# Fourteen experts cast beforehand in place of ten, with casts in four stages, rows cleared four per run, and two sets of gathered weights

**Profiler page.** One profiled execution on the slowest core, in us unless ns is written; L12 is line 12 of the kernel. 1 busy time (PEld: TensorE's weight loads), 2 busy tenths in 40 slices (PEclk: granted clock), 3 DMA queues, 4 the chain that ended last, 5 costly groups with the idle time before them and its releaser, 6 DMA issues.

```text
span 1753.7 us, 32264 instructions; the slowest of 8 cores (1714.8 to 1753.7 us)
## 1 busy us (share of the span) xinstructions
PE 1149.3 (66%) x9987; PEld 741.3 (42%) x10108; DVE 815.8 (47%) x1766; ACT 642.9 (37%) x1539; POOL 631.5 (36%) x713
## 2 busy tenths in 40 slices
PE   1778996997658564835971178678678679678600
PEld 1345553554335442614650155445445446345400
DVE  1335775674356365961435033333334235234357
ACT  1455674665359894851430011111111111111123
POOL 2224554562235232311325544344344335344100
PEclk9898999999855797967975599888889889889855
DMA  9796888689764998059653467978998989899688
GB/s 198 132 145 151 155 160 147 141 163 155 117 197 141 223 191 186 25 104 208 170 166 134 160 117 187 200 169 190 202 189 185 210 165 214 215 162 216 244 253 322
DMA packets 130658, 307.38 MB, mean 175 GB/s; under 512 B 37717, under 2 KB 78805, under 8 KB 115196
## 3 DMA queue, kind: packets, MB, share of 16 engines
q0 software_dynamic: 54592, 166.28, 50.1%
q1 hardware_dynamic: 75900, 139.02, 28.0%
HBM read 533.48 MB, written 133.39 MB: 380 GB/s over the span
## 4 chain that ended last, share of the span: by engine, by line
PE 37%; DMA 32%; issue 8%; SPq 7%; ACT 5%; DVE 5%; POOL 3%; POOLq 1%; ACTq 0%; DVEq 0%
DMA arena<-ewu,arena 17%; PE p_pf L454 8%; PE p_pf L1725 8%; SPq L1111 6%; DMA KS<-arena 5%; PE p_pf L1713 5%; DMA H<-arena 4%; DMA out<-arena 3%; DMA arena<-w_in 3%; PE p_pf L474 3%; PE p_pf L1737 2%; PE p_pf L1765 1%; PE p_pf L492 1%; POOLq L326 1%; PE p_pb L1309 1%
## 5 line engine op out<-in xcount | busy, mean ns | idle before, releaser
L454 PE MATMUL p_pf<-arena 128*128 128x512 bf16 x976 | 230.3, 384 | 15.5 <-DMA arena<-w_in 11.0
L1725 PE MATMUL p_pf<-arena 128*128 128x512 bf16 x450 | 135.3, 467 | 134.9 <-DMA arena<-ewu,arena 131.3
L1713 PE MATMUL p_pf<-arena 128*128 128x192 bf16 x2048 | 175.2, 247 | 0.0
L1713 PEld LDWEIGHTS p_pf<-arena 128*128 128x128 bf16 x2048 | 170.6, 98 | 7.8 <-issue 0.4
L454 PEld LDWEIGHTS p_pf<-arena 128*128 128x128 bf16 x1024 | 97.5, 99 | 117.6 <-issue 16.6
L1725 PEld LDWEIGHTS p_pf<-arena 128*128 128x128 bf16 x480 | 54.0, 116 | 208.3 <-issue 179.4
L1190 ACT ACTIVATE arena<-p_pf,arena 128x512 bf16<-128x512 f32 x192 | 123.2, 729 | 36.1 <-PE p_pf L1139 35.3
L1889 DVE TENSOR_TENSOR arena<-arena,p_pf 128x512 bf16<-128x512 f32 x30 | 20.6, 687 | 247.7 <-PE p_pf L1725 247.7
L1802 ACT ACTIVATE arena<-p_pf 128x192 f32<-128x192 f32 x128 | 40.6, 330 | 213.6 <-PE p_pf L1713 201.2
L1166 PE MATMUL p_pb<-arena 128*64 128x128 bf16 (+1 forms) x1280 | 66.5, 244 | 61.2 <-DVE arena L1210 21.1
L1210 POOL TENSOR_TENSOR arena<-arena 128x512 bf16<-128x512 bf16 x48 | 56.3, 1172 | 122.0 <-ACT arena L1190 122.0
(11 more groups left out here) (261 smaller groups left out, 2649.1 us busy)
## 6 DMA issues: line engine op xcount, KB each, us to landing
arena<-xw SPq DMA_DIRECT2D x48, 512.0 KB, 5.7
arena<-ewg POOLq DMA_DIRECT2D x22, 1024.0 KB
arena<-ewu POOLq DMA_DIRECT2D x22, 1024.0 KB
arena<-ewd POOLq DMA_DIRECT2D x22, 1024.0 KB
XB<-arena SPq DMA_DIRECT2D x78, 258.0 KB, 12.1
arena<-YT SPq DMA_DIRECT2D x16, 1024.0 KB, 11.7
WGS<-ewg POOLq DMA_DIRECT2D x10, 1024.0 KB, 12.0
WUS<-ewu POOLq DMA_DIRECT2D x10, 1024.0 KB, 11.2
```

The lines of the kernel that those rows point to most:

```text
L454: ins = e.matmul(t[:, 0:c1 - c0], lhsT=xnT[i % 2][:, c, :], rhs=win[:, c, c0:c1], start=(c == 0), stop=(c == 7))
L1713: ins = e.matmul(pf[u % 3][:, t * 256:t * 256 + CAP], lhsT=w[:, c, fc * 128:(fc + 1) * 128], rhs=xT[ex % 2][:, c, :], start=(c == 0), stop ...
L1725: ins = e.matmul(pf[u % 3][:, :], lhsT=xTo[:, c, :], rhs=w[:, c, :], start=(c == 0), stop=(c == 7))
```

**Old kernel.**

| | before |
|---|---|
| time, median of 3 runs | 1739.62 us (1734.86 to 1743.62) |
| the profiled execution's own time | 1755.37 us |
| its span in the profile (slowest core, core 4) | 1753.7 us |
| spans of the eight cores | 1714.8 to 1753.7 us |
| PE / DVE / ACT / POOL busy | 66% / 47% / 37% / 36% |
| DMA moved | 307.38 MB, mean 175 GB/s |
| queue of GpSimd (q0): bytes, share of 16 engines | 166.28 MB, 50.1% |
| queue of SyncE (q1): bytes, share of 16 engines | 139.02 MB, 28.0% |
| chain that ended last | PE 37%, DMA 32%, issue 8%, SyncE's queue 7% |

**Computes.**

```python
u = rmsnorm(h); proj = u @ w_in                    # 1024 -> 3104 columns
mixed = concat(gla_both_directions(proj), dilated_attention(proj))   # 512 + 512
h = h + mixed @ w_out
u = rmsnorm(h)
g = argmax(u @ wg + bg)                            # 1 of 4 groups
top2 of the 8 experts of that group, softmax weights
# each token goes to 2 of 32 experts
y = (silu(x @ w_gate[e]) * (x @ w_up[e])) @ w_down[e]   # 1024 -> 512 -> 1024
h = h + sum of the two weighted y
return rmsnorm(h)
```

**Modification.**

- PRE has 14 experts in place of 10, so 42 casts of 1 MB (written) in place of 30. In A 22 of them are issued, in G 7, in B 9 (by GpSimd, between its masks), in C 4. C waits for the first 38 before it loads experts 0 and 1.
- XB is cleared by 20 stores of up to 512 rows, four neighbouring rows from each partition, in place of 78 stores of 128 rows; they are issued in three parts around the value loads.
- The overflow weights have two sets of tiles in place of one, and are gathered two experts ahead, ahead of the load of the expert four further on. One set is cleared by VectorE, one by GpSimd.
- w_in is laid out by the host so that each column group is one contiguous run per partition; its band and triangle constants come after it.
- The constants of the start are cut to those that A needs, the others are loaded in A; the last norm's vector and all tiles of H2 for stage F are loaded near the end of M.

The diff, cut to its core:

```diff
-    PRE = (3, 6, 9, 12, 15, 18, 21, 24, 27, 30)
+    PRE = (3, 5, 7, 9, 12, 14, 16, 18, 21, 23, 25, 27, 29, 31)
+    CAST_A = (5, 7, 8, 9, 10, 11, 12, 13, 14, 15, 16, 17, 18, 19, 20, 21, 22, 23, 25, 27, 29, 31)
+    CAST_G = (1, 3, 5, 7, 9, 11, 13)
+    CAST_B = (2, 7, 12, 17, 22, 27, 32, 37, 42)
+    CAST_C = (3, 6, 10, 13)
...
-        OVW = W0 - 2 * 6144
+        OVW = W0 - 3 * 6144
+        for i in range(2):
+            wgo.append(sb("wgo%d" % i, [128, 8, 512], BF16))
+            wuo.append(sb("wuo%d" % i, [128, 8, 512], BF16))
+            wdo.append(sb("wdo%d" % i, [128, 4, D], BF16))
...
         def sp_const(e):
-            for i in range(3):
-                sp_x(e, i)
+            sp_x(e, 0)
+            e.dma_start(out=n1bc, in_=vecs[0:1, :].partition_broadcast(128)).then_inc(c_n1, 16)
+            sp_x(e, 1)
...
-            w_v = w_in.rearrange("(c p) n -> p c n", p=128)
-            for c0, c1 in ((1536, 1568), (256, 512), (512, 1024)):
-                e.dma_start(out=win[:, :, c0:c1], in_=w_v[:, :, c0:c1]).then_inc(c_win, 16)
+                e.dma_start(out=wtile[c0].rearrange("p c n -> p (c n)"), in_=w_in[:, o:o + 8 * (c1 - c0)]).then_inc(done, 16)
...
         def pe_A(e):
-            e.wait_ge(c_sp, C_SP)
-            e.wait_ge(c_pool, 48)
-            e.wait_ge(c_dve, 1)
+            e.wait_ge(c_pool, 16)
...
         def pool_A(e):
-                if 4 <= n < NTW:
-                    cast(e, 3 * len(PRE) * (n - 4) // (NTW - 4), 3 * len(PRE) * (n - 3) // (NTW - 4))
+                if n in CAST_A:
+                    cast(e, CAST_A.index(n), c_pre)
...
+        def empty_rows(e, k0, k1):
+            for k in range(k0, k1):
+                n = min(4, (NROW - 512 * k) // 128)
+                e.dma_start(out=XB[512 * k:512 * k + 128 * n, :].rearrange("(p a) c -> p (a c)", a=n),
+                            in_=zx[:, 0:n * (XW // 2)]).then_inc(c_zero, 16)
         def sp_B(e):
-            for blk in range(NROW // 128):
-                e.dma_start(out=XB[blk * 128:(blk + 1) * 128, :], in_=zx).then_inc(c_zero, 16)
+            empty_rows(e, 0, 6)
             for u in range(16, 24):
                 if u == 20:
+                    empty_rows(e, 6, 12)
...
+            empty_rows(e, 12, NZ)
...
         def pool_B(e):
                 if by_pool(idx):
+                    if idx // 4 in CAST_B:
+                        cast(e, NCG + CAST_B.index(idx // 4), c_pre)
                     mask(e, idx, pl_mk)
...
         def pool_C(e, bound):
-            e.wait_ge(c_pre, 16 * 3 * len(PRE))
+            e.wait_ge(c_pre, 16 * NCB)
             for io in range(NTO):
+                if io in CAST_C:
+                    cast(e, NCB + CAST_C.index(io), c_prec)
...
         def pool_M(...):
             gather_rows(0)
-            gather_gu(0)
-            gather_d(0)
             gather_rows(1)
+            gather_w(0)
+            gather_w(1)
             for ex in range(NEXP):
-                if has_ov(ex + 1):
-                    e.wait_ge(p_gu, 2 * GU0[ex + 1] - 2 * min(ex + 1, NOV))
-                    gather_gu(ex + 1)
                 e.wait_ge(p_dn, DN0[ex + 1])
-                if has_ov(ex + 1):
-                    gather_d(ex + 1)
                 if has_ov(ex + 2):
+                    gather_w(ex + 2)
                     e.wait_ge(p_tx, TX["to", ex][0] + 1)
                     gather_rows(ex + 2)
                 if ex + NBUF < NEXP:
                     load_expert(e, ex + NBUF)
```

More of the change, by code:

```diff
@@ L138, in build_program @@
         ME = AR.off
+        cm = sb("cm", [128, 4, 128])
+        trib = sb("trib", [128, 256], BF16)
+        rvec = sb("rvec", [128, 170])
+        idx1 = sb("idx1", [128, NTO], I32)
+        idx2 = sb("idx2", [128, NTO], I32)
         n2bc = sb("n2bc", [128, D])
@@ L158, in build_program @@
         M1 = AR.off
-        win = sb("win", [128, 8, INW], BF16)
+        wtile = {c0: sb("win%d" % c0, [128, 8, c1 - c0], BF16) for c0, c1 in WIN_COLS}
         xt = [sb("xt%d" % i, [128, D]) for i in range(3)]
@@ L219, in build_program @@
         mgA = sb("mgA", [128, 8, 4, 128], BF16)
+        oms = [sb("oms%d" % i, [128, 4]) for i in range(2)]
+        nm2 = sb("nm2", [128, 2])
+        m2 = sb("m2", [2, 2])
+        m1 = sb("m1", [1, 4])
+        VX = AR.off
         mixb = [sb("mixb%d" % i, [128, 512], BF16) for i in range(3)]
-        oms = [sb("oms%d" % i, [128, 4]) for i in range(2)]
-        VX = AR.off
+        AR.off = VX
+        zxf = sb("zxf", [128, 4, XW // 2])
+        zx = zxf.rearrange("p a b -> p (a b)").bitcast(I32)
         AR.off = MC + 512
@@ L279, in build_program @@
             wdb.append(sb("wdb%d" % i, [128, 4, D], BF16))
-        OVW = W0 - 2 * 6144
-        assert OVW >= ROUT
+        OVW = W0 - 3 * 6144
+        assert W0 - 2 * 6144 >= ROUT and OVW >= ME2 + NTO * (XW // 2)
+        wgo, wuo, wdo = [], [], []
         AR.off = OVW
-        wgo = sb("wgo", [128, 8, 512], BF16)
-        wuo = sb("wuo", [128, 8, 512], BF16)
-        wdo = sb("wdo", [128, 4, D], BF16)
+        for i in range(2):
+            wgo.append(sb("wgo%d" % i, [128, 8, 512], BF16))
+            wuo.append(sb("wuo%d" % i, [128, 8, 512], BF16))
+            wdo.append(sb("wdo%d" % i, [128, 4, D], BF16))
         AR.off = ME
@@ L300, in build_program @@
         ysc = [sb("ysc%d" % i, [128, 512]) for i in range(NYB)]
-        yso = [sb("yso%d" % i, [128, D]) for i in range(NYB)]
+        yso = [sb("yso%d" % i, [128, D]) for i in range(2)]
         yix = [sb("yix%d" % i, [128, 2], I32) for i in range(NYB)]
@@ L305, in build_program @@
         wto = [sb("wto%d" % i, [128, 2]) for i in range(2)]
-        HL0 = OVW - 3 * D
-        assert AR.off <= HL0
+        assert AR.off <= OVW
         NF = 5
-        AR.off = HL0
-        hl = [sb("hl%d" % i, [128, D]) for i in range(9)]
+        AR.off = OVW
+        hl = [sb("hl%d" % i, [128, D]) for i in range(12)]
         AR.off = W0
-        hl += [sb("hl%d" % i, [128, D]) for i in range(9, NTO)]
+        hl += [sb("hl%d" % i, [128, D]) for i in range(12, NTO)]
+        fnbc = sb("fnbc", [128, D])
         junk3 = sb("junk3", [128, D], BF16)
@@ L337, in sp_const @@
             e.dma_start(out=cm, in_=cmat).then_inc(c_sp, 16)
+            e.dma_start(out=wz, in_=wz_d).then_inc(c_sp, 16)
             e.dma_start(out=vc, in_=vcol).then_inc(c_sp, 16)
             e.dma_start(out=cst, in_=cs_t).then_inc(c_sp, 16)
-            e.dma_start(out=wz, in_=wz_d).then_inc(c_sp, 16)
-            e.dma_start(out=n1bc, in_=vecs[0:1, :].partition_broadcast(128)).then_inc(c_sp, 16)
-            e.dma_start(out=n2bc, in_=vecs[1:2, :].partition_broadcast(128)).then_inc(c_sp, 16)
@@ L343, in sp_const @@
[L343 to L348, removed]
+            sp_x(e, 2)
@@ new lines, in build_program, with sp_const_late @@
+        C_SP = 64
+        def sp_const_late(e):
+            e.dma_start(out=n2bc, in_=vecs[1:2, :].partition_broadcast(128)).then_inc(c_late, 16)
+            e.dma_start(out=gnbc, in_=vecs[3:4, 0:512].partition_broadcast(128)).then_inc(c_late, 16)
+            e.dma_start(out=rbbc, in_=rb_d[0:1, :].partition_broadcast(128)).then_inc(c_late, 16)
+            e.dma_start(out=wr, in_=wr_d.rearrange("(c p) n -> p c n", p=128)).then_inc(c_late, 16)
+            e.dma_start(out=rvec, in_=rvec_d).then_inc(c_late, 16)
@@ L350, in pool_const, with columns @@
+        C_LATE = 80
         def pool_const(e):
+            def columns(k, done):
+                c0, c1 = WIN_COLS[k]
+                o = 8 * sum(b - a for a, b in WIN_COLS[:k])
+                e.dma_start(out=wtile[c0].rearrange("p c n -> p (c n)"), in_=w_in[:, o:o + 8 * (c1 - c0)]).then_inc(done, 16)
             e.dma_start(out=identb, in_=cmat[:, 0, :]).then_inc(c_pool, 16)
-            e.dma_start(out=band, in_=band2.rearrange("k p n -> p k n")).then_inc(c_pool, 16)
-            e.dma_start(out=trib, in_=tri_d).then_inc(c_pool, 16)
@@ L363, in pool_const @@
-            e.memset(zxf, 0.0).then_inc(c_zx, 1)
-            e.wait_ge(c_zx, 1)
-            e.memset(zxf[:, 512:513], 4.0 * OWN).then_inc(c_zx, 1)
+            for k in range(3):
+                columns(k, c_win)
+            for k in range(3, 5):
+                columns(k, c_win2[0])
+            for k in range(5, 8):
+                columns(k, c_win2[1])
+            e.dma_start(out=band, in_=band2.rearrange("k p n -> p k n")).then_inc(c_band, 16)
+            e.dma_start(out=trib, in_=tri_d).then_inc(c_band, 16)
@@ L374, in dve_const @@
             e.memset(lrT[0][32:33, :], 1.0)
-            e.memset(lrT[1][32:33, :], 1.0)
-            e.wait_ge(c_sp, C_SP)
-            for h in range(4):
-                ins = e.tensor_copy(out=maskFB[:, h, :], in_=cm[:, 1 + h // 2, :])
-            ins.then_inc(c_dve, 1)
+            e.memset(lrT[1][32:33, :], 1.0).then_inc(c_dve, 1)
         ld_x = [sem("ld_x%d" % i) for i in range(3)]
@@ L453, in columns @@
                 for c in range(8):
```

(82 more changed lines are left out.)

39 lines of the change are left out of this document (16 added, 23 removed).

**Forecast.** The prediction took the DMA engines to set the pace in the expert stage. Its terms, 60 + 30 + 8 + 15 - 32 = 81 us less, gave 1660 us, range 1612 to 1705.

**After the run.** Faster: a run takes 4.4% less time than it did.

| | before | after |
|---|---|---|
| time, median | 1741.62 us (4 runs) | 1687.63 us (4 runs, 1664.45 to 1792.28) |
| ratio of after to before | | 0.9563, 95% interval 0.9498 to 0.9629 |
| profiled execution: its own time, its span | 1755.37 us, 1753.7 us | 1666.61 us, 1665.0 us |
| PE / DVE / ACT / POOL busy | 66% / 47% / 37% / 36% | 71% / 49% / 39% / 38% |
| DMA moved | 307.38 MB, mean 175 GB/s | 319.96 MB, mean 192 GB/s |

What follows compares the result with a forecast made beforehand.

Steps and rivals of the forecast that it cites:

- Step 1: Expert stage: four more experts cast beforehand and overflow weights gathered two experts ahead take 60 us off the DMA-paced stage.
- Step 2: First stage: losing 8 of 30 casts saves 30 us, and a shorter list of constants at the start 8 more.
- Step 3: Merge of the recurrent heads: casts moved into the middle stages add 10 us.
- Step 4: Attention: values issued after six of twenty clearing stores no longer queue behind the clearing of the rows, 15 us less.
- Step 5: Output projection, DMA engines already at 0.74: casts moved into the middle stages add 20 us.
- The end: End of the kernel: the later loads add 2 us.
- The strongest way to slower: Middle stages DMA-held, all 130 us of casts exposed; expert stage gives 36 us, first stage 30: about 1804 us; slower 0.04.

**Why the time fell, and where the forecast was right and wrong.**

**The outcome.** The forecast was 1660 us, between 1612 and 1705, and faster. The kernel takes 0.9563 of the time before (0.9498 to 0.9629), about 1665 us. That the total came within 6 us is luck: four of its terms were off by 15 to 32 us each and cancelled.

**The main cause.** The time fell because TensorE no longer waits, expert by expert, for the gathered weights of overflow blocks, whose gathers stood behind the next expert's 3 MB load in GpSimd's DMA queue. With this input all these gathers are empty (90 of them moved 0.05 MB), yet each had to land. With one set of gathered weights put back in the changed kernel the program took 1.0002 of the time before, and the expert stage rose from 590.4 to 656.2 us. With the gathers left out of the kernel before, and nothing else changed, the program took 0.9618 of its time and the expert stage fell from 673.4 to 605.6 us. With both sets but each gather issued behind the load, 42.0 us of the stage's 83.0 were lost again, and the program took 0.9751 of the time before. So half of the gain hangs on the place in the queue, ahead of the load, and the second set is what allows that place; the other half stays with two sets even behind the load. There a gather need no longer wait until the set before it has been used, which is read from the code and was not tried by itself.

The Trainium skill, in "DMA: Bandwidth & Descriptors", section "Queues, rings and completion order", says that a DMA's semaphore increment is a strongly ordered write which lands only after every earlier write from that DMA engine. The runs agree: gathers with next to no bytes, issued behind a load, held TensorE for 131.3 us in all on core 4. Whether it is this rule that holds them or only their turn in the queue, the runs do not tell apart.

**Step 1, the expert stage: "I count 60 us less", with the DMA engines setting the pace.** It gave 83.0 us. The mechanism was named, but its two parts were weighed wrongly: 36 us were put down to the casts taken out and the rest to the standing in line. The runs show 23.8 us for the four experts with two sets, and 17.2 with one set, which is within the spread between executions; for the second set they show 59.2 us (ten experts) to 65.8 (fourteen). The statement that DMA throughput set the pace was wrong for the kernel before: its DMA engines were 0.88 busy, and the same bytes went through at 0.98 once the wait was gone. It is true only of the kernels without the wait: with two sets and ten experts the engines were 0.98 to 0.99 busy through the middle of the stage, with one set and fourteen 0.81 to 0.84. Nor did the forecast see that the gathers were empty, which the queue's byte count shows.

**Step 2, the first stage: 30 us for eight casts fewer, 8 for the shorter start.** It gave 67.0 us. With 30 casts put back into it the stage took 477.7 us in place of 422.0, so the casts and their cadence were worth 55.7 us and the rest of the change in this stage, the shorter start and the new layout of the input projection's weights, 11.3. The start was sized about right. For the casts the forecast had worked out 52 us of DMA time, near the truth, and then counted little more than half of it, for no stated reason. VectorE's waits for stores, 54.5 us on core 7 before, were 0.6 after.

**Step 3, the merge of the recurrent heads: 10 us more.** It was 41.6 us. Seven casts came into a stage of 86 us that loads its operands by DMA as it goes; without them it took 85.8 us. The forecast gave no reason for its 10 us. The DMA engines were 0.57 busy in this stage before, and 0.86 after: their idle time there was not free. Per cast the merge paid 5.9 us and the first stage gained 7.0. On core 7, TensorE waited 39.9 us for keys with the casts, 5.3 without:

```profile
PE p_pb L949 <- DMA arena<-KS: 39.9, 4, 28.0
```

```profile
PE p_pb L950 <- DMA arena<-KS: 5.3, 1, 5.3
```

The same page of the Trainium skill, in "Issuing engines are not separate DMA queues", says that DMAs of all issuing engines run on the same 16 DMA engines and interleave. The traces agree: on core 7 a 256 KB load of keys took 3.6 us to land before and 5.9 after (medians), though SyncE issues it and GpSimd the casts.

**Step 4, attention: 15 us less from rows cleared in fewer, larger stores.** The stage changed by 0.3 us. The mechanism was right in kind: without casts in the stage it took 178.9 us, 16.7 less than before, and the chain of waits of core 7 before lay for 46% of the stage on SyncE's issuing of the clearing stores. The wait of 20.2 us is only part of it: the stage became 21.6 us shorter on cores 4 and 6, which had that wait, and still 12 us shorter on cores 5 and 7, which waited under 2 us. But nine casts moved into it cost 16.4 us. The forecast named the twenty casts of the middle stages and then put a price on those of the merge and the projection only.

**Step 5, projection and router: 20 us more.** It was 19.9. Leaving out three of its four casts, and attention's nine ahead of them, gave 9.5 us. That the sum fits says little of its parts: what the other 10.4 us are, the fourth cast, a queue that the casts before it have filled, or something else, was not tried. The end, 2 us more by the forecast, was 0.4 less.

**What the fourteen experts brought.** Nothing that can be measured in the total: with ten experts and all the rest of the change the program took 0.9648 of the time before (0.9582 to 0.9714) against 0.9563 (0.9498 to 0.9629), and the stages of four cores add up to 1650.6 against 1651.7 us. The expert stage wins 23.8 us by them, attention and projection lose 16.4 and 9.5. The strongest way to slower, all 130 us of casts exposed, came about by 41.6 + 16.4 + 9.5 = 67.5 us, and was paid for by the first stage's 55.7 and the 23.8.

**What to carry to other kernels.**

A DMA that moves nothing can land only after the load ahead of it in its queue, and what waits for it then waits for that load: ask of each wait what stands before the awaited transfer, and issue small transfers that something waits for ahead of the bulk, with the buffer that this needs. Take a queue's bytes apart, as they tell which transfers are empty. A cast moved from one stage to another takes its price with it where the stage loads as it goes: here 7.0 us in the first stage, 5.9 in the merge, 1.8 in attention and 3.2 in the projection (there with attention's casts gone too), so the place matters more than the number.

**What was not expected of the hardware.**

Taking the empty gathers out of the kernel before, 90 indirect transfers with next to no bytes, shortened its expert stage by 67.8 us, and TensorE's wait for them (131.3 us on core 4) was followed by 71.7 us of waiting for the gathered rows, the next transfer of the same queue. A wait's total in the trace is therefore not its worth, here about twice of it. Nor is it a bound: in the merge the waits for keys grew by 34.6 us and the stage by 41.6.

Clearing XB by stores of 1032 KB with four neighbouring rows from each partition, in place of stores of 258 KB with one, went with a fall of TensorE's wait for the last values from 19.6 to 3.4 us on core 6, while cores 5 and 7 waited under 2 us for them before already (1.9 us on core 7): a wait read on the slowest core alone can be absent on its neighbours.
